# One hybrid diffusion layer on eight cores: token statistics taken once from a token-major copy, and a float32 output projection whose attention half is normalised in the second recurrence step

## The edit

Four things change; the inputs get one more array, `x_tokens` (the units' tokens again, tokens on the partitions: 7 blocks of 1 MB).

1. **Unit statistics.** During the input projection ACT's DMA queue loads `x_tokens[j]`, ACT squares it with a sum along the free axis (14 instructions of 128x1024), and after the projection the root and the reciprocal of all 14x128 tokens are taken once, on a 128x14 tile. Where `unit_sums` stood, PE writes the row of unit j to all partitions (`unit_row`: two float32 products with the identity), and ACT copies it to `rbc` (`take_unit_row`). `square_unit`, `add_squares`, `unit_norm`, `unit_root`, `unit_rstd` go, for all seven units. `project_unit` now waits for that copy.
2. **Attention half.** Its squares are taken at the start of step 1 into a tile of their own, summed in step 1, and `normalise_mix(0)` stands in step 2. It scales `oT` in place, with the gain in the same instruction, one for each 128 features.
3. **Output projection** in float32: 64 products instead of 192 of fp32r. w_out has 8 buffers that SP loads directly after the last unit's projection, four of them over the ring's cut buffers, so POOL's first four `stream_lo` of the FFN now also wait for output tiles 4 to 7. The cuts of w_out and of the mix go. Output tile 4 waits for the four parts of the normalised half one after the other.
4. **Squares of x1** are added on DVE (7 instructions of 128x258), and PE sums them in one ones matmul.

```diff
@@ ScalarE, input projection
+                def load_tokens(j):
+                    if j >= 2:
+                        act.wait_ge(s_tsq, 2 * (j - 1))
+                    act.dma_start(x_tok[j % 2][:], a["x_tokens"][j]).then_inc(s_xt[j % 2], 16)
+                def square_tokens(j):
+                    act.wait_ge(s_xt[j % 2], j // 2 * 16 + 16)
+                    for b in range(2):
+                        act.activation(x_tok[j % 2][:, b], x_tok[j % 2][:, b], ACT.Square, accum_out=tok_sum[:, 2 * j + b:2 * j + b + 1]).then_inc(s_tsq, 1)
+                load_tokens(0)
+                load_tokens(1)
                 for n, kind in enumerate(IN_TILES):
+                    if 3 <= n < 3 + UNITS:
+                        square_tokens(n - 3)
+                        if n - 1 < UNITS:
+                            load_tokens(n - 1)
...
+                act.wait_ge(s_tms, 1)
+                act.activation(tok_rstd[:], tok_ms[:], ACT.Sqrt).then_inc(s_trt, 1)
+                def take_unit_row(j):
+                    act.wait_ge(s_row, j + 1)
+                    if j >= 2:
+                        act.wait_ge(s_xev, 2 * (j - 1))
+                    act.activation(rbc[j % 2][:], psum[:, 2 * (j % 2), 0:UNIT], ACT.Copy).then_inc(s_rs, 1)
@@ ScalarE, recurrence
                 for j in range(UNITS):
+                    if j == 1:
...
+                        act.activation(mix_sq[:], oT[:], ACT.Square).then_inc(s_msq, 1)
                     for p in STEP_PASSES[j]:
                         gates(p)
+                        if p == STEP_PASSES[j][-1] and j + 1 < UNITS:
+                            take_unit_row(j + 1)
...
                     decays(STEP_PASSES[j])
-                    if j + 1 < UNITS:
-                        unit_root(j + 1)
-                    if j + 2 < UNITS:
-                        square_unit(j + 2)
+                    if j == 1:
+                        act.wait_ge(s_mms, 1)
+                        act.activation(rst[:], rst_v[:], ACT.Sqrt).then_inc(s_mrt, 1)
                     take_row(j)
@@ TensorE
-                            unit_sums(pe, psum[:, 2 * ((j + 1) % 2), 0:UNIT], sq_unit, ones, j + 1, s_add, s_sum)
+                            unit_row(pe, psum[:, 2 * ((j + 1) % 2), 0:UNIT], tok_rstd, ident, j + 1, s_trs, s_row)
+                        if p == STEP_PASSES[j][-1] and j == 1:
+                            square_sums(psum[:, 1, 0:EXT], 1, s_msum)
...
-                            for i, (w_part, x_part) in enumerate(((s_hi, mix_hi), (s_hi, mix_lo), (s_lo, mix_hi))):
-                                mm = pe.matmul(psum[:, m, 0:EXT], w_part[c][:, (m - m0) * RT + k, :], x_part[:, first + k, :],
-                                               start=(half == 0 and k == 0 and i == 0), stop=(half == 1 and k == RT - 1 and i == 2))
+                            if half == 1 and m == 0:
+                                pe.wait_ge(s_mn, RT + k + 1)
+                            mm = pe.matmul(psum[:, m, 0:EXT], w_out[n][:, (m - m0) * RT + k, :], (oT, i_ring[0])[half][:, k, :],
+                                           start=(half == 0 and k == 0), stop=(half == 1 and k == RT - 1))
@@ VectorE
                 for j in range(UNITS):
...
+                    if j == 1:
+                        add_mix_squares(0)
+                    if j == 2:
+                        normalise_mix(0, oT)
...
                     for p in passes:
                         input_scale(p)
-                    if j + 1 < UNITS:
-                        unit_rstd(j + 1)
-                    if j + 2 < UNITS:
-                        add_squares(j + 2)
                     for p in passes:
                         if p in SCANNED:
                             scan(p)
@@ GpSimd
                 def stream_lo(n):
-                    pool.wait_ge(s_shi, n + 1)
+                    pool.wait_ge(s_shi, n - OUTS + 1)
+                    if n < OUTS + EARLY:
+                        pool.wait_ge(s_used, n - EARLY + 1)
```

235 lines of the change are left out of this document (101 added, 134 removed).

## The program it belongs to

```python
h  = modulate(rms_norm(x, norm1_g), sh1, sc1)          # per token statistics over 1024 features
hc = modulate(rms_norm(ctx, norm1_g), csh1, csc1)
xr, xg, q, k, v = jnp.split(h @ w_in, IN_SPLITS, axis=-1)
xr = dwconv(xr, rnn_conv_w, rnn_conv_b, RNN_CONV_LEFT)
y_l, _ = rglru_bidir(xr, xrc, ...)                     # two linear scans over all 2048 tokens
rnn_l = jax.nn.gelu(xg) * y_l                          # 512 features
a_l, _ = windowed_attention(rope_2d(q), rope_2d(k), v, qc, kc, vc, sink)   # 512 features
out_l = jnp.concatenate([rms_norm(rnn_l, gn_rnn), rms_norm(a_l, gn_attn)], axis=-1) @ w_out
x = x + g1 * out_l
x = x + g2 * conv_ffn(modulate(rms_norm(x, norm2_g), sh2, sc2), w_up, conv_w, conv_b, w_down)
return rms_norm(x, final_g)
```

## Baseline

| | |
|---|---|
| median of 3 runs (lowest, highest) | 775.62 us (767.5, 794.35) |
| the profiled execution | 765.98 us |
| its span on the slowest core, core 2 | 764.1 us |
| spans of the other cores | 758.2 to 763.9 us |
| mean granted TensorE clock of the cores | 0.872 to 0.887 |

### Its profile

How to read it: one execution, slowest core, us unless ns; L and a number is a source line. 1 busy time by engine, 2 the same in 40 slices (tenths; PEclk the granted TensorE clock), 3 DMA queues, 4 the chain that set the end, 5 groups by cost and what they waited for, 6 DMA issues and landing times.

```text
span 764.1 us, 9484 instructions; the slowest of 8 cores (758.2 to 764.1 us)
## 1 busy us (share of the span) xinstructions
PE 596.5 (78%) x3642; PEld 505.4 (66%) x3642; DVE 513.6 (67%) x903; ACT 330.2 (43%) x509; POOL 235.9 (31%) x104
## 2 busy tenths in 40 slices
PE   3564999766777799495889995266389999999994
PEld 1233999764633378383767773166289999999993
DVE  2589367216367439887999997785655677767765
ACT  3414231114244446364566546412454544554432
POOL 0235351322000015141412213521534665566520
PEclk9955899868589999798989997577779999999997
DMA  8980131435000043232434125232325556555511
GB/s 268 336 275 0 56 111 56 123 98 193 0 1 0 20 173 140 81 138 83 193 137 150 65 90 220 83 97 98 110 80 172 190 170 199 191 187 174 190 53 55
DMA packets 22813, 96.58 MB, mean 126 GB/s; under 512 B 2288, under 2 KB 6384, under 8 KB 19824
## 3 DMA queue, kind: packets, MB, share of 16 engines
q1 hardware_dynamic: 21728, 94.91, 37.0%
q10 hardware_dynamic: 1040, 1.06, 0.4%
HBM read 91.75 MB, written 1.05 MB: 121 GB/s over the span
## 4 chain that ended last, share of the span: by engine, by line
PE 55%; DVE 25%; DMA 7%; ACT 6%; issue 3%; SPq 2%; POOL 1%; ACTq 0%; DVEq 0%
PE psum L1018 16%; PE psum L913 9%; PE psum L1031 8%; PE psum L840 6%; DMA wmod<-in_w_mod 6%; PE psum L936 4%; PE psum L893 3%; PE psum L794 2%; DVE xc L1221 2%; DVE x_own L1118 2%; PE psum L979 2%; DVE gated_input L1307 2%; DVE xc L1219 1%; DVE row_max L1246 1%; DMA win_raw<-in_w_in 1%
## 5 line engine op out<-in xcount | busy, mean ns | idle before, releaser
L528 POOL TENSOR_TENSOR stream_lo<-stream_raw,stream_hi 128x1024 fp32r<-128x1024 f32 x50 | 120.0, 2417 | 128.2 <-ACT stream_hi L701 128.2
L1018 PE MATMUL psum<-h_hi,stream_hi 128*128 128x258 f32 x352 | 101.7, 289 | 11.5 <-DVE h_lo L1450 11.4
L1018 PE MATMUL psum<-h_hi,stream_lo 128*128 128x258 f32 x352 | 100.6, 286 | 0.0
L1018 PE MATMUL psum<-h_lo,stream_hi 128*128 128x258 f32 x352 | 100.5, 286 | 0.0
L913 PE MATMUL psum<-x_unit,wxr 128*128 128x256 f32 x448 | 98.5, 381 | 0.6 <-issue 0.6
L913 PEld LDWEIGHTS psum<-x_unit,wxr 128*128 128x128 f32 x448 | 84.6, 190 | 17.0 <-issue 5.9
L504 POOL TENSOR_TENSOR gated_input<-gated_input,xc 128x1024 f32<-128x1024 f32 (+1 forms) x11 | 26.3, 2389 | 190.0 <-ACT gated_input L646 190.0
L936 PE MATMUL psum<-xc,gate_w 128*128 128x256 f32 (+1 forms) x176 | 52.9, 457 | 34.4 <-issue 12.7
L701 ACT ACTIVATE stream_hi<-stream_raw 128x1024 fp32r<-128x1024 f32 x74 | 75.1, 1050 | 10.0 <-PE psum L1031 9.9
L1467 DVE TENSOR_TENSOR act<-silu_gate,conv_val 128x256 f32<-128x256 f32 x22 | 45.0, 2046 | 50.2 <-ACT silu_gate L769 50.1
L840 PE MATMUL psum<-h_own_hi,win_hi 128*128 128x258 f32 (+4 forms) x176 | 58.3, 331 | 24.7 <-POOL win_lo L476 12.5
(11 more groups left out here) (249 smaller groups left out, 1355.2 us busy)
## 6 DMA issues: line engine op xcount, KB each, us to landing
stream_raw<-in_stream SPq DMA_DIRECT2D x74, 512.0 KB, 4.3
wmod_rest<-in_w_mod SPq DMA_DIRECT2D x8, 2048.0 KB, 8.7
wmod<-in_w_mod SPq DMA_DIRECT2D x4, 2048.0 KB, 25.8
win_raw<-in_w_in SPq DMA_DIRECT2D x14, 512.0 KB, 4.2
x_unit<-in_x_units SPq DMA_DIRECT2D x7, 1024.0 KB, 5.2
gate_w<-in_gates SPq DMA_DIRECT2D x11, 512.0 KB, 4.4
x_own<-in_x_own SPq DMA_DIRECT2D x4, 1046.0 KB, 13.0
x_ext<-in_x_own ACTq DMA_DIRECT2D x1, 1032.0 KB, 5.6
```

The source lines that it names most:

```text
L528: nc.gpsimd.tensor_tensor(s_lo[c][:], s_raw[n % RAW_RING][:], s_hi[c][:].bitcast(F32), ALU.subtract).then_inc(s_slo["pool"], 1)
L1018: mm = pe.matmul(psum[:, bank, 0:EXT], w_part[c][:, kt, :], x_part[:, kt, :], start=(kt == 0 and w_part is s_hi and x_part is h2_hi), stop ...
```

## On the chip

The kernel now needs 3.6% less time.

Four executions of the changed kernel gave a median of 743.85 us (743.61 to 747.81), four of the kernel before 775.53 us (767.5 to 794.35). The ratio is 0.9637, 95% interval 0.9555 to 0.9719: faster, near the forecast of 740 and inside its range. The profiled executions, both on core 2, are 743.61 against 765.98 us, so 22.4 us were gained where the sum of the steps said 29.4. The rest of the text asks where the missing 7 us went.

The account below looks back on a forecast made before the run. TensorE bounds projection and FFN, TensorE and VectorE alternate in the first recurrence steps, VectorE's list sets the last pass; terms sum to −29.4, 736.6 us from the 765.98 profile, plus 3.4 gives 740, range 729 to 757.

Parts of the forecast that it names:

- T1: Input projection with token loads and squares on ScalarE: +1.5 us, bounds 0 and +5.
- the tokens cost the projection: Rival: ScalarE's order sets the projection, squares and issues cost 14 us net, result 752 us; chance 0.10.
- T2: Before attention, token root, mean and small VectorE operations ahead of the first row_max: +0.5 us, between 0 and 2.8.
- T3: Attention: unit 0's square additions and TensorE's wait for VectorE at the transposes go: −2.4 us, other end 0.
- T4: Recurrence steps up to unit 4's projection, VectorE's list shortened: −8 us, bounds −11 and −5; later steps give nothing.
- The first rival: Half given back in the recurrence: T4 −3, T5 −9, T6 −3, T8 −1, about 750 us; chance 0.17.
- T5: Last pass to rnn, VectorE's list shortened, GpSimd's scan_input late next: −12.9 us, bounds −9 and −13.5.
- T6: From rnn to output tile 4, cold tile 3 the later: −5.2 us, bounds −3 and −6.5.
- T8: From the mean of x1 to h2, operations no longer blocked by GpSimd: −3.4 us, at worst 0.
- T7: Output tiles 4 to 7 in float32 (14.1 us) and a 4.5 us tail: +0.5 us, bounds −0.9 and +1.5.
- the FFN: FFN and end: 0 change, TensorE busy 196.8 of 210 us and its ring filled earlier.
- The clock rival: TensorE needs the reduced clock for denser float32 products: 28 us more, about 765 us; chance 0.02.

Follow-up runs that it names:

- e1: Changed kernel with only the first two of seven token blocks loaded, all squares kept on those two; 772.02 us, ratio 0.9806 to the kernel before.
- e6: Changed kernel with part 2 undone, the attention half's squares, sum and normalisation again in the last pass; 762.7 us, ratio 0.9701 to the kernel before.
- e4: Changed kernel with token blocks loaded from the end of the adaLN chunks, root in tile 7; all nine executions disturbed, 775.48 to 789.25 us, no ratio.

## Looking back

### Why the prediction was right, and where it was wrong

- **T1, the failed step.** The prediction gave "a little for 7 MB that share the DMA engines with w_in (they are 31% busy)" and bounded the term at +5; it was +7.95 on core 2, outside the bound, and +5.1 or more on all eight. The list on ScalarE was followed rightly, query copy to rotation to wxr to load to first product with no slack, but its start was wrong: 121.90 for the copy in place of 117.5, because the eighth w_in load landed 10.91 us after its issue. The error was to take the mean share of a 95 us stretch for that of the moment: around the load the share was 0.73 already before the change (105 to 115 us), and 0.97 from 110 to 120 us after it. With the copy 4.4 later, the first product of the ninth tile came 5.5 us later (133.63 for 128.12), where 1.4 were forecast; 0.8 of it is a later start of the whole stage. Its 24 products then took 5.61 us in place of 3.18, at a granted clock of 0.50 from 133 to 138 us, behind a wait of 3.67 us; that is another 2.4. Together these are the 7.95 but for 0.05. The rival "the tokens cost the projection" named the sign and not the cause: it priced ScalarE's order, which e1 shows to cost nothing by itself.
- **T2 and T3.** +0.5 and −2.4 were forecast, −4.4 measured, below the lower bound of −2.4 for the two together. The 1.9 us at row_max are real, and the stop of 2.15, now 0.27, pays for them. At the place of the earlier trace rows the transposes gained 1.4 us, less than T3, and the four products behind them another 1.7, cold before and warm now; near the end of the stage four such products are cold now (3.62 for 1.93) and give that back. The rest is partly clock too: from xg to unit 0 0.90 was granted, 0.82 before. That this is the whole of it is not shown, and over the cores it scatters from 0.0 to −5.9.
- **T4.** −8 forecast, −6.25 measured, within its bounds, and the place was right: the step to unit 4, with steps of 22.0 behind. The composition was off: unit 3 came 0.1 and not 1.2 earlier, since the mix sums and the normalisation cost 4.4 to 6.2 (e6) in steps 1 and 2. I had 6.9 of work there and counted most of it as covered. That T4 came out near −8 all the same is in part luck: part 1 gave more than I had counted. The first rival's mechanism was at work, but T4 lost 1.8 us to the forecast and not the rival's 5, and T5, T6 and T8 lost nothing. (The rival's own terms add up to −15.9 and not −17; its "about 750" is not touched by that.)
- **T5.** Right in size and in what is late next: the last scan begins as GpSimd's scan_input ends. Of it 9.2 to 9.5 us belong to the cuts that float32 makes needless (e6), 3.4 to 3.7 to the early half.
- **T6.** −5.2 forecast, −5.5 measured: tile 3 cold, 5.19, was the later of the two, as said.
- **T7.** +0.5 forecast, +1.7 measured, just above the bound of +1.5. The 14.1 us of float32 were right: 14.11. The Trainium skill (FP8 and Floating Point Precision, TensorE Precision Notes) with its four passes gave an estimate 1.5 us above that; here too the measured product, 14.11/32 = 441 ns, is below it. The tail took 5.7 in place of 4.5: the four additions 3.5 with their stop, then the one product 1.23, where the one at 497.07 took 0.68.
- **T8 and the FFN.** −3.4 as forecast; 0 forecast, +0.4 measured.
- **From the profile to the median** I added 3.4 us; the timed runs lay 0.2 above the profiled one. That 3.2 too much hides nearly half of the 7.0 too little in the sum: it is luck that 740 came within 4 us.
- The clock rival did not come: 0.891 was granted on core 2, 0.872 before.

### What to carry to other kernels

Before adding transfers, read the DMA share in windows of ten microseconds around each load that something waits for, not over the stage: 31% in the mean was 73% in the ten microseconds around the one load with no slack. When work is moved out of a tight list, price the place it goes to by undoing the move alone: the early half looked like a part of a 13 us gain and was worth about nothing on the two cores that could be compared. An operation that stops for another engine has a price that depends on its moment; removing a delay ahead of it can bring the stop back.

### What the runs showed of the hardware

- A 512 KB load that lands in 3.44 to 3.60 us took 10.91 (changed kernel) and 11.82 us (e4) with two 1 MB blocks and the 256 KB key copies in flight, at a DMA share of 0.97 from 110 to 120 and from 110 to 116 us; the key copies themselves went from 5.4 and 5.9 (e1) to 12.1 and 14.0 us. With the key copies alone beside it the same load took at most 4.3 us (kernel before, core 2).
- The same two-input VectorE operation on 128x1 took 2.15, 0.27 or 2.12 us: each time, and on all cores of all runs, it ended within 0.03 us of the GpSimd instruction into which it fell, so its price was what that instruction had left.
- The float32 product with the matrix of ones (two records) took 0.68 us at 497.07 and 1.23 at 521.84, after an idle time of 4.42 and of 4.43 us: equal pauses, different granted clock (0.91 from 497 to 498 us, 0.50 from 521.8 to 523). What decides between them these runs do not show.
